# Dealing the second half of the up tiles over the DMA engines too, with its duplicates collected as three 16-bit parts

## The edit

Tiles 16 to 31 are ranked, seated and dealt as tiles 0 to 15 were. Ranks and seats of batches 4 to 6 lie between rows of comparisons, those of batch 7 around the second merge. The moved weights of batches 4 to 7 are made after the second merge, behind `apply(13)`. The `dealt` matrices now rotate through 24 places. For tiles 16 to 31, the 0/1 matrix is bf16, and the float32 weight is split in three parts, each the upper 16 bits of what was left; each `collect` matmul in float32 becomes three in bf16. The matmuls without use now follow tiles 28 and 29 only, where they followed 25 to 29.

```diff
-BUSY_FROM, BUSY_TO, BUSY = 25, TILES - 3, 4
+BUSY_FROM, BUSY_TO, BUSY = 28, TILES - 3, 4
-DEALT = 4
+DEALT = TILES // BATCH
+SEATED = 24
+RANK_AT_ROW, SEAT_AT_ROW = {20: 4, 24: 5, 28: 6}, {21: 4, 26: 5, 30: 6}
+DEAL_AFTER_UP = 13
...
+    same_bf = [part[:].bitcast(BF16)[:, 0:SPLIT] for part in same]
+    rest = at("rest", [P, 2, HALF, OWN], F32, o_grep)
+    thirds = [part.bitcast(BF16).rearrange("p i (t h) -> p i t h", h=2)[:, :, :, 1]
+              for part in (spread[:, HALF:TILES], rest[:, 0], rest[:, 1])]
...
+            kept_as = same if i < HALF else same_bf
...
-            for cb in range(lo // COLS, hi // COLS):
-                first = max(lo, cb * COLS)
-                part = cb % 4 * OWN
-                m = matmul(ps[part:part + OWN, B_EXTRA[cb // 4], first - cb * COLS:COLS], spread[:, i, :],
-                           same[n % len(same)][:, first - h * SPLIT:(cb + 1) * COLS - h * SPLIT],
-                           start=(i == 0), stop=(i == 4 * cb + 3))
+            first_part = [(spread[:, i, :], same[n % len(same)])]
+            parts = first_part if i < HALF else [(third[:, i - HALF, :], same_bf[n % len(same)]) for third in thirds]
+            for t, (weights, seen) in enumerate(parts):
+                for cb in range(lo // COLS, hi // COLS):
+                    first = max(lo, cb * COLS)
+                    part = cb % 4 * OWN
+                    m = matmul(ps[part:part + OWN, B_EXTRA[cb // 4], first - cb * COLS:COLS], weights,
+                               seen[:, first - h * SPLIT:(cb + 1) * COLS - h * SPLIT],
+                               start=(i == 0), stop=(i == 4 * cb + 3 and t == len(parts) - 1))
...
         def deal_weights(b):
-            pe.wait_ge(extra_added, 1)
+            pe.wait_ge(extra_added, BATCH * b // HALF + 1)
             pe.wait_ge(dealt_ready, b + 1)
+            if BATCH * b >= HALF:
+                pe.wait_ge(merged, b - HALF // BATCH + 1)
...
-            pe.wait_ge(merged, min(i // BATCH, DEALT) + 1)
+            pe.wait_ge(merged, i // BATCH + 1)
...
+            if ROW_END[i] == n + 1 and i in RANK_AT_ROW:
+                rank_batch(RANK_AT_ROW[i])
+            if ROW_END[i] == n + 1 and i in SEAT_AT_ROW:
+                seat_batch(SEAT_AT_ROW[i])
...
+            if i == DEAL_AFTER_UP:
+                for b in range(HALF // BATCH, DEALT):
+                    deal_weights(b)
...
+            if late:
+                after = slice(BATCH * b - HALF, BATCH * (b + 1) - HALF)
+                done = 2 * (b - HALF // BATCH)
+                dve.wait_ge(third_ready, done + 1)
+                v_.tensor_tensor(rest[:, 0, after, :], spread[:, tiles, :], thirds[0][:, after, :],
+                                 ALU.subtract).then_inc(third_ready, 1)
+                dve.wait_ge(third_ready, done + 2)
+                v_.tensor_tensor(rest[:, 1, after, :], rest[:, 0, after, :], thirds[1][:, after, :],
+                                 ALU.subtract).then_inc(spread_ready, 1)
...
         keep_dealt(0)
-        aim_in_place(4)
+        mark(4)
+        put(4)
+        aim(4)
         keep_dealt(1)
-        aim_in_place(5)
+        mark(5)
+        put(5)
+        aim(5)
         keep_dealt(2)
-        aim_in_place(6)
+        mark(6)
+        put(6)
+        aim(6)
         keep_dealt(3)
-        aim_in_place(7)
+        mark(7)
         keep_extra(1)
+        put(7)
         merge(1)
-        dve.wait_ge(extra_added, 2)
-        dve.wait_ge(keep_1_ready, DEALT)
-        v_.tensor_tensor(spread[:, HALF:TILES, :], spread[:, HALF:TILES, :], bcast(keep_1[:], OWN), ALU.mult).then_inc(merged, 1)
+        aim(7)
+        for b in range(HALF // BATCH, DEALT):
+            keep_dealt(b)
```

More of the change, by code:

```diff
@@ L219, in bass_hymba_peer_block @@
     later, _ = place("later", [P, TILES, SLOTS // SPLIT])
-    keep, _ = place("keep", [P, HALF], BF16)
-    keep_1, _ = place("keep_1", [P, HALF])
-    skip, _ = place("skip", [P, HALF])
+    keep, _ = place("keep", [P, TILES], BF16)
     seat_of, _ = place("seat_of", [P, P])
-    seat_u, _ = place("seat_u", [P, HALF], U32)
+    seat_u, _ = place("seat_u", [P, TILES], U32)
     before, _ = place("before", [P, P], BF16)
@@ L228, in bass_hymba_peer_block @@
     top[0] = o_pool
-    dealt, _ = place("dealt", [P, HALF, P])
+    dealt, _ = place("dealt", [P, SEATED, P])
     total, _ = place("total", [P, TILES])
@@ L304, in bass_hymba_peer_block @@
                                                      sem("seated"))
-    counted, total_ready, skip_ready, keep_1_ready = (sem("counted"), sem("total_ready"), sem("skip_ready"),
-                                                      sem("keep_1_ready"))
-    seat_step = sem("seat_step")
+    counted, total_ready = sem("counted"), sem("total_ready")
+    seat_step, third_ready = sem("seat_step"), sem("third_ready")
     seat_of_ready, weights_dealt, sum_kept = sem("seat_of_ready"), sem("weights_dealt"), sem("sum_kept")
@@ L549, in _ @@
             seen = ps[:, B_SAME[USES.index(("same", n)) % 2]:B_SAME[USES.index(("same", n)) % 2] + 2, :]
-            nc.scalar.activation(same[n % len(same)][:, lo - h * SPLIT:hi - h * SPLIT],
+            kept_as = same if i < HALF else same_bf
+            nc.scalar.activation(kept_as[n % len(same)][:, lo - h * SPLIT:hi - h * SPLIT],
                                  seen.rearrange("p a c -> p (a c)")[:, lo - h * SPLIT:hi - h * SPLIT], ACT.Relu,
@@ L848, in seat_batch @@
             for i in range(BATCH * b, BATCH * (b + 1)):
-                m = matmul(ps[:, B_RANK, TILES + i:TILES + i + 1], dealt[:, i, :], index_f[:, i:i + 1], start=True,
+                m = matmul(ps[:, B_RANK, TILES + i:TILES + i + 1], dealt[:, i % SEATED, :], index_f[:, i:i + 1], start=True,
                            stop=True)
@@ L853, in deal_weights @@
         def deal_weights(b):
-            pe.wait_ge(extra_added, 1)
+            pe.wait_ge(extra_added, BATCH * b // HALF + 1)
             pe.wait_ge(dealt_ready, b + 1)
+            if BATCH * b >= HALF:
+                pe.wait_ge(merged, b - HALF // BATCH + 1)
             for i in range(BATCH * b, BATCH * (b + 1)):
-                m = matmul(ps[:, B_DEALT, i * OWN:(i + 1) * OWN], dealt[:, i, :], spread[:, i, :], start=True, stop=True)
+                m = matmul(ps[:, B_DEALT, i % HALF * OWN:(i % HALF + 1) * OWN], dealt[:, i % SEATED, :], spread[:, i, :], start=True, stop=True)
             m.then_inc(weights_dealt, 1)
@@ L896, in _ @@
                     collected += 1
-                if n == 0:
-                    rank_batch(3)
-                else:
+                rank_batch(7 if n else 3)
+                if n:
                     apply(9)
@@ L902, in _ @@
                 turn(u, n)
-                if n == 0:
-                    seat_batch(3)
+                seat_batch(7 if n else 3)
                 continue
@@ L925, in _ @@
             apply(i)
+            if i == DEAL_AFTER_UP:
+                for b in range(HALF // BATCH, DEALT):
+                    deal_weights(b)
             if BUSY_FROM <= i <= BUSY_TO:
                 stay_busy()
-        pe.wait_ge(merged, DEALT + 1)
+        pe.wait_ge(merged, DEALT)
         rows = ring[up_load(TILES - 1) % RING][:, :].rearrange("p (j b c) -> p b j c", j=PIECES, b=4)
@@ L1143, in weigh @@
         def weigh(b):
+            if BATCH * b == HALF:
+                dve.wait_ge(fg_kept, 1)
             tiles = slice(BATCH * b, BATCH * (b + 1))
@@ L1148, in weigh @@
             dve.wait_ge(weight_ready, b + 1)
+            late = BATCH * b >= HALF
             v_.tensor_tensor(spread[:, tiles, :], fold32[:].rearrange("p (a t) -> p a t", a=1).broadcast_to((P, BATCH, OWN)),
-                             bcast(weight[:, tiles], OWN), ALU.mult).then_inc(spread_ready, 1)
+                             bcast(weight[:, tiles], OWN), ALU.mult).then_inc(third_ready if late else spread_ready, 1)
+            if late:
[7 more added lines that the diff above has]
+                                 ALU.subtract).then_inc(spread_ready, 1)
         def keep_extra(half):
@@ L1160, in mark @@
             if b:
-                with nc.allow_low_precision("whole numbers up to 12"):
+                with nc.allow_low_precision("whole numbers up to 28"):
                     v_.tensor_reduce(kept_before[:, b:b + 1], keep[:, 0:BATCH * b], AX.X, ALU.add).then_inc(counted, 1)
@@ L1175, in put @@
             dve.wait_ge(seat_step, 2 * b + 2)
-            v_.tensor_tensor(dealt[:, tiles, :], bcast(seat_u[:, tiles], P),
+            if BATCH * b >= SEATED:
+                dve.wait_ge(weights_dealt, b - SEATED // BATCH + 1)
+            first = BATCH * b % SEATED
+            v_.tensor_tensor(dealt[:, first:first + BATCH, :], bcast(seat_u[:, tiles], P),
                              seat_of[:].rearrange("p (a c) -> p a c", a=1).broadcast_to((P, BATCH, P)),
@@ L1185, in aim @@
                              None, ALU.add).then_inc(index_up_ready, 1)
[L1187 to L1197, removed]
```

(4 more changed lines are left out.)

## What the kernel has to compute

```python
u = jnp.take(down, ib, axis=0)
hidden = jnp.einsum("rd,rhkd->rhk", xb, u)
act = gb * jax.nn.gelu(hidden, approximate=False)
v = jnp.take(up, ib, axis=0)
return jnp.einsum("rhk,rhkd->rd", act, v)
```

## Where the time went without the edit

| | |
|---|---|
| time, median of 3 runs | 397.29 us (396.82 to 397.36) |
| time of the profiled execution, and its span | 396.2 us, 394.6 us |
| spans of the 8 cores | 393.5 to 394.6 us |
| TensorE busy | 296.9 us (75%) |
| VectorE, ScalarE, GpSimd busy | 145.3, 119.4, 103.9 us |
| HBM read | 132.83 MB, 337 GB/s over the span |
| DMA in the 40 slices of the span | 9 tenths or more in all but the first and last |
| granted TensorE clock, mean | 0.821 on the slowest core |

### One profiled run, no edit

One profiled execution on the slowest core, in us unless ns is written; L12 is line 12 of the kernel. 1 busy time (PEld: TensorE's weight loads), 2 busy tenths in 40 slices (PEclk: granted clock), 3 DMA queues, 4 the chain that ended last, 5 costly groups with the idle time before them and its releaser, 6 DMA issues.

```text
span 394.6 us, 5503 instructions; the slowest of 8 cores (393.5 to 394.6 us)
## 1 busy us (share of the span) xinstructions
PE 296.9 (75%) x1832; PEld 109.7 (28%) x1834; DVE 145.3 (37%) x270; ACT 119.4 (30%) x242; POOL 103.9 (26%) x101
## 2 busy tenths in 40 slices
PE   0699675888579677577547357889998999999674
PEld 0233222336123111033005121223233543452132
DVE  0600814500100020306125779999997500011001
ACT  2021101010500021111001165998878365420001
POOL 1000000024000000000575228880646553325300
PEclk9999998899755586856555556999899979998999
DMA  7999999999999999999999999999999999999993
GB/s 196 323 357 342 339 334 342 349 350 319 332 340 325 349 355 342 341 341 331 320 341 345 338 329 345 342 336 337 327 337 331 328 344 339 339 322 345 336 327 120
DMA packets 18927, 129.60 MB, mean 328 GB/s; under 512 B 2600, under 2 KB 2984, under 8 KB 3368
## 3 DMA queue, kind: packets, MB, share of 16 engines
q1 hardware_dynamic: 9074, 65.22, 48.9%
q0 software_dynamic: 9392, 63.26, 47.3%
q10 hardware_dynamic: 434, 0.76, 0.6%
HBM read 132.83 MB, written 0.26 MB: 337 GB/s over the span
## 4 chain that ended last, share of the span: by engine, by line
DMA 33%; PE 23%; SPq 23%; DVE 8%; issue 7%; ACT 4%; POOL 1%; POOLq 0%; DVEq 0%; ACTq 0%
DMA ring<-in_weights 27%; SPq L338 21%; PE ps L814 7%; DMA ring<-in_up,index 6%; PE ps L879 5%; DVE ring L1140 5%; PE ps L796 4%; ACT same L550 3%; SPq L342 2%; PE ps L593 1%; PE ps L858 1%; PE ps L825 1%; PE ps L667 1%; PE ps L799 1%; PE ps L849 1%
## 5 line engine op out<-in xcount | busy, mean ns | idle before, releaser
L550 ACT ACTIVATE same<-ps,small 128x1024 f32<-128x1024 f32 (+7 forms) x80 | 76.5, 961 | 33.7 <-PE ps L796 24.6
L418 POOL DMA_INDIRECT ring<-in_down,index x32 | 49.7, 1554 | 120.4 <-PE ps L593 94.2
L1140 DVE SCALAR_TENSOR_TENSOR ring<-ring,xrep 128x2048 f32<-128x2048 f32 x32 | 71.9, 2287 | 14.9 <-DMA ring<-in_down,index 14.9
L593 PE MATMUL ps<-ring,hg 128*64 128x512 f32 x192 | 50.1, 653 | 26.7 <-DVE fold_rep L956 13.8
L814 PE MATMUL ps<-same,spread 128*32 128x512 f32 (+3 forms) x288 | 54.4, 607 | 3.9 <-DVE spread L1149 3.5
L414 POOL DMA_INDIRECT ring<-in_up,index_up x31 | 41.4, 1335 | 54.5 <-DVE index_up L1184 24.3
L593 PE MATMUL ps<-ring,xg 128*32 128x512 f32 x128 | 28.1, 951 | 22.0 <-DMA ring<-in_weights 22.0
L796 PE MATMUL ps<-code 32*128 32x512 bf16 (+3 forms) x144 | 33.8, 400 | 8.6 <-ACT same L550 8.1
L879 PE MATMUL ps<-ring,spread 128*32 128x512 f32 x216 | 33.8, 638 | 3.2 <-DMA ring<-in_up,index_up 3.2
L593 PE MATMUL ps<-ring,mix 128*32 128x512 f32 x128 | 23.8, 830 | 8.5 <-DMA ring<-in_weights 8.5
L593 PEld LDWEIGHTS ps<-ring,hg 128*64 128x64 f32 x192 | 14.5, 148 | 55.6 <-issue 55.5
(11 more groups left out here) (198 smaller groups left out, 288.2 us busy)
## 6 DMA issues: line engine op xcount, KB each, us to landing
ring<-in_weights SPq DMA_DIRECT2D x60, 1024.0 KB, 33.4
pool_w<-in_pool_w SPq DMA_DIRECT2D x1, 1024.0 KB, 36.6
keys<-in_keys SPq DMA_DIRECT2D x1, 1024.0 KB, 33.4
hT<-in_hT ACTq DMA_DIRECT2D x1, 512.0 KB, 4.3
ring<-in_down,index POOLq DMA_INDIRECT x32, 30.3
ring<-in_up,index_up POOLq DMA_INDIRECT x31, 21.4
out<-out_sb SPq DMA_DIRECT2D x1, 192.0 KB, 2.1
vec<-in_vec ACTq DMA_DIRECT2D x1, 160.0 KB, 9.8
```

Source lines behind the costliest of these rows:

```text
L418: nc.gpsimd.indirect_dma_start(rows[:, :], None, down_d, bass.IndirectOffsetOnAxis(ap=index[:, i:i + 1], axis=0)).then_inc(s_rows[load % R ...
L550: nc.scalar.activation(same[n % len(same)][:, lo - h * SPLIT:hi - h * SPLIT], seen.rearrange("p a c -> p (a c)")[:, lo - h * SPLIT:hi - h ...
L593: m = matmul(ps[part:part + width, bank, :], stationary[:, k0 + k, :], ring[c % RING][:, k * COLS:(k + 1) * COLS], start=(r == 0 and k * w ...
L1140: v_.scalar_tensor_tensor(out=rows, in0=rows, scalar=1.0, in1=xrep[:], op0=ALU.mult, op1=ALU.mult, accum_out=hidden[:, i:i + 1]).then_inc( ...
```

## Timing with the edit

Slower: a run takes 1.6% more time than it did.

The changed kernel takes 403.77 us (402.77 to 405.81, 4 runs) against 397.21 us (396.82 to 397.36, 4 runs): a ratio of 1.0165 with an interval of 1.0127 to 1.0202. It is slower by 6.6 us. A second measurement on another chip gave 1.0204 (1.0167 to 1.0241). The spans of the 8 cores, which lay between 393.5 and 394.6 us, now lie between 395.0 and 402.4 us in one execution.

The account below looks back on a forecast made before the run. The prediction took the transfer of the up rows as the bound. TensorE's terms summed to near zero, late indexes and buffers were covered, and dealing gained 1.0 us: 397.3 - 1.0 = 396.3 us, range 394.9 to 398.0.

Parts of the forecast that it names:

- The kernel is bound by transfers, and the chain to the end hangs on the last gather.: Up rows, where the change acts: transfer bound; last gather issued at 366.8 us, landing 22 us later, with the end waiting on it.
- Dealing wins half of a 2.0 us uneven drain, 1.0 us.: End, from 382 us: the mean DMA engine idles about 2.0 us; even dealing leaves half the spread, gaining about 1.0 us.
- TensorE's added and saved work is near zero.: On TensorE: some 9 us of deals and seats, plus small ranks, against 6 us from collects and 2.6 us from idle matmuls.
- the 9 us forecast: On TensorE: 16 more deal matmuls and 16 seats at about 0.28 us, added work of some 9 us.
- 6 us were estimated: On TensorE: about 40 collects of 512 columns or less become three bf16 ones, saving 6 us of their 54 us.
- The 2.6 us for the 12 matmuls without use: On TensorE: 12 idle matmuls are removed, saving 2.6 us.
- The queue of 22 us covers late indexes and late buffers.: Gather queue: index chain and freeing of buffers come some microseconds later, but the last gather's 22 us wait covers that.
- VectorE's subtractions lie ahead of the first merge and delay no transfer.: On VectorE, ahead of the first merge: the subtractions delay no transfer; no time was charged for them.
- The strongest way to the other side: TensorE ends late, 398.5 us.: Tail: added work outruns savings or clock falls to 1.2 GHz, adding 1 to 2 us; chance of slower overall 0.23.

## Afterwards

### Why the prediction missed

The prediction was 396.3 us, a gain of 1.0 us, with a range up to 398.0. The kernel took 403.77 us. It missed in direction.

The step that failed is the one that put TensorE's part at nothing: its added and saved work was to cancel, and it was to stay behind the transfers. The main cause: the change makes TensorE the engine that ends last, and of the time added on it the larger part is clock, the smaller one work. In core 2, the slowest one after the change, the last `apply` ends at 389.6 us before and 397.5 us after. Worked out from its trace: between the first merge and the last `apply` it spends 26.5 us at 1.2 GHz where it spent 10.2 us, which costs half of the 16.3 us more, 8.1 us, since a tile of `apply` takes 1.77 us at that clock and 0.88 us at 2.4 GHz; its work at 2.4 GHz grows by 1.3 us ahead of the second merge and 1.5 us behind it; the first merge comes 0.6 us sooner; and TensorE had 2.4 us of slack against the transfers, its gaps behind the second merge. That makes 7.9 us, which is what is seen. This is a reckoning from two traced executions; the record of others agrees in size, with a mean granted clock of 0.813 in 4 executions against 0.826 in 7 before, 12 us more at 1.2 GHz per core.

Experiments show parts of it. With the 16 late deal matmuls left out, the kernel was 5.4 us faster than the changed one (399.85 against 405.21 us), and with 4 us of wide matmuls without use in their place it was 3.1 us faster (402.13 us), of which the traces show 1.5 us as clock. With all tiles dealt but no three-part collects the kernel took 406.61 us where the kernel before took 402.12 us on the same chip, at the same mean granted clock (0.824 and 0.823), so the clock is not seen to have a part in the 4.5 us there. With three-part collects and no more dealing it took 402.32 us, at 0.814, with transfers still last: the 3.5 us of work that the parts save are in the main paid back in clock, 2 us of them between the merges by its trace.

- *The kernel is bound by transfers, and the chain to the end hangs on the last gather.* True before. After, the gathers end at 389.0 us on average, 0.5 us later than before, and TensorE's last `apply` up to 8 us later. The step lacked the question how near TensorE was behind. Core 1 showed no gap in TensorE at 384 to 386 us, so its slack was under 1 us; the gaps behind the second merge were 2.4 to 7.7 us in the other cores.
- *Dealing wins half of a 2.0 us uneven drain, 1.0 us.* Not seen. The last landing came at 389.0 us on average against 388.5 before. Two kernels on one other chip, one dealing all tiles with float32 collects and one with three-part collects and no more dealing, had it at 393.0 and 393.2 us on average: 0.2 us, with no test of what else differs. Some of the drain is steeper (a DMA share of 0.96 at 386 to 388 us in core 2 after, where it was 0.39 before), but the gathers are issued later (the last at 385.7 us, was 373.0) and move at 315 GB/s from 360 to 380 us where it was 333.
- *TensorE's added and saved work is near zero.* The failed step. The work grows by 1.3 and 1.5 us, 2.8 us in all, and the sum had no term for the clock, 8.1 us in core 2. Of its terms, dealing is 4.3 us ahead of the second merge and 4 us of deals behind it, near the 9 us forecast. The parts save 3.5 us where 6 us were estimated: the float32 collects of up to four column blocks overlap on TensorE (8 of their matmuls, 607 ns long in the mean, in 1.06 to 1.35 us), and the three-part ones save only about 0.2 us each time. The 2.6 us for the 12 matmuls without use stand in none of the rows named for them; four took 1.04 us before, and of what they give back 0.9 us goes again into the wait for ScalarE's copy that they had covered.
- *The queue of 22 us covers late indexes and late buffers.* True: behind the second merge no `apply` matmul in any core waits more than 0.03 us for a row. But little of the queue is left. In core 2 the last gather is issued at 385.7 us and lands at 390.0, where it took 16 us from its issue before.
- *VectorE's subtractions lie ahead of the first merge and delay no transfer.* True, but they delay the merge itself: the four subtractions ahead of it take about 1.6 us, and TensorE waits as long. Core 2, VectorE's merge before and TensorE's wait for it after:

```profile
318.81 0.69 DVE L1204 TENSOR_TENSOR spread<-spread,ps 128x512 f32<-128x512 f32 x1 [0.36 <-PE ps L825]
```
```profile
319.03 0.36 PE L802 MATMUL ps<-code 32*128 32x256 bf16 x1 [1.56 <-DVE spread L1223]
```

- *The strongest way to the other side: TensorE ends late, 398.5 us.* In part the right mechanism, mis-sized and misplaced, and its 398.5 us lay outside the range given. The clock doesn't fall at the end for want of idle matmuls; it is 1.00 from 384 us to the last `apply`. It is low for 14 to 17 us that begin between 310 and 317 us, around the first merge, in 6 of 8 cores again for 3.4 us at about 345 to 351 us, and for 3 to 10 us behind the second merge.

What brings the clock down is shown in part. With three bf16 parts alone the low stretch at the first merge was 10 to 24 us, with dealing alone 7 us in seven cores and 10 us in one, before the change 7 us in all (both with 3.4 us more a little ahead of it in two cores): so the parts lengthen it. The falls at 345 to 351 us are in the kernels that deal (7 of 8 cores with dealing alone) and not in the one with the parts alone; the mean clock over all executions doesn't show that dealing alone costs clock. What the engine did around the first merge: 32 matmuls of 32 columns, 4 seats of one column, a wait of 1.6 us, and collects that are over sooner. The Trainium skill, TensorE: Matmul & The Clock Gate, says in its section on psum-queue depth-cycling that frequent, very short idle times between groups of matmuls make the clock swing between its two levels, at a cost in throughput. The trace agrees that only 0.50 and 1.00 occur, and short waits stand ahead of the fall (0.26, 0.30 and 0.54 us, just before it in core 1). It doesn't show them inside the stretch: there TensorE is 17.90 us busy in 18 us at a mean of 0.53. Whether the wait or the narrow matmuls weigh more stays open: filling the wait with 8 wide matmuls did not lessen the time at 1.2 GHz between the merges (13.1 us against 12.9), and a first merge without VectorE's delay wasn't tried with the parts in place.

Open too is how much of the rest, about 2.7 us over the kernel before when the late deals are out, is work and how much is clock ahead of the second merge; the reckoning by halves puts 1.3 us on work and 3.8 us on the clock there, part of it hidden by transfers.

### What to carry to other kernels

When a kernel is bound by transfers to the end, ask how far the next engine is behind, core by core, before adding work to it: here TensorE had 1 to 8 us of slack, and the slowest core counts. Price a change on TensorE twice, as work at the full clock and as what it does to the clock: here the three-part collects saved 3.5 us of work, and a longer time at 1.2 GHz took at least 2 us of it back. Look too at what matmuls without use cover before taking them out. A gain in the balance of transfers counts only if issue times and the engine behind them let it through.

### What was not expected of the hardware

- TensorE's clock was low while the engine was nearly always busy: 17.90 us busy of 18 us at a mean granted clock of 0.53 in one core of the changed kernel.
- Eight full-width bf16 matmuls put where the clock had fallen took 3.57 us, twice their time at 2.4 GHz (18 of them took 4.06 us there), and the kernel with them was 4.6 us slower, though TensorE had been waiting there for 1.6 us.
- The same kernel differs from core to core by 7 us in one execution (395.0 to 402.4 us) once TensorE sets its end, where it was 1.1 us while transfers did; its runs spread over 3.0 us instead of 0.5 us.
